# Scores of two branches as three fp32r passes over heads turned in pairs

## What was changed

In branches B and D, the transposes take two heads at a time (128 channels) into four banks. ScalarE writes the rounded (fp32r) part of each, scaled, and VectorE then the remainder. `q_hi` and `q_lo` share memory with `oT_hi` and `oT_lo`; `kT` of branches A and C now lies in `proj[0]`. A score is three fp32r passes and at least 256 columns wide. Branch D writes its normed q and k densely in pairs. Two small loads bring D's gains for both halves of the partitions. The second buffer of expert rows moves into `kn`, and the last of the eight start-up weight pieces goes to the slot of the third.

```diff
@@ -45,6 +45,7 @@
 SCALE = [HD ** -0.5, HD ** -0.5, C_QK ** -0.5, HD ** -0.5]
 ROWS = [HD + 2, HD, C_QK, HD]
 A, B, C, D = range(4)
+SPLIT = (B, D)
 BLOCKS = SEQ * 2 // P + N_EXP - 1
 ADA_CHUNKS = 48
 ADA_FIRST = 16
@@ -235,7 +236,9 @@
         qn = sb("qn", [P, NT, HEADS, C_QK])
         kn = sb("kn", [P, NT, HEADS, C_QK])
         qT = sb("qT", [P, HEADS, SEQ])
-        kT = sb("kT", [P, HEADS, SEQ])
+        k_hi = sb("k_hi", [P, 2, SEQ], F32R)
+        k_lo = sb("k_lo", [P, 2, SEQ], F32R)
+        gain2 = sb("gain2", [P, DEPTH, 2])
         gate = sb("gate", [P, NT, D_MODEL])
         merged = sb("merged", [P, NT, D_MODEL])
         logit = [sb(f"logit{i}", [P, 512]) for i in range(3)]
@@ -275,7 +278,7 @@
         w_tok = sb("w_tok", [P, 2, NT])
         x_rows = nc.dram_tensor("x_rows", (BLOCKS * P, D_MODEL), F32).ap()
         y_rows = nc.dram_tensor("y_rows", (BLOCKS * P, D_MODEL), F32).ap()
-        x_blk = [a[:].rearrange("p h c -> p (h c)")[:, 0:D_MODEL] for a in (qT, kT)]
+        x_blk = [qT[:].rearrange("p h c -> p (h c)")[:, 0:D_MODEL], kn[:].rearrange("p t h d -> p (t h d)")[:, 0:D_MODEL]]
         y_blk = [a[:].rearrange("p t c -> p (t c)") for a in val]
         g_bc = proj[0][:].rearrange("p t c -> p (t c)")[:, 0:D_MODEL]
         g_mix = tmp_x = proj[0][:].rearrange("p t c -> p (t c)")[:, D_MODEL:2 * D_MODEL]
@@ -289,11 +292,11 @@
             bank[name] = ctx.enter_context(nc.psum_tensor(name, [P, 512], F32))
 
 
-        flat2 = [a[:].rearrange("p a c -> p (a c)") for a in (aux, gate, merged, proj[0], proj[1], qT, kT)]
+        flat2 = [a[:].rearrange("p a c -> p (a c)") for a in (aux, gate, merged, proj[0], proj[1], qT)]
         raw_slots = [raw[0], raw[1], flat2[0]] + [f[:, i:i + 2048] for f in flat2[1:3] for i in (0, 2048)] + flat2[3:]
         raw_slots += [raw[1][:, 0:1024], raw[1][:, 1024:2048]]
         HALVES = len(raw_slots) - 2, len(raw_slots) - 1
-        EXPERT_SLOTS, START_SLOTS = 7, (0, 1, 2, 3, 7, 8, 9, 10)
+        EXPERT_SLOTS, START_SLOTS = 7, (0, 1, 2, 3, 7, 8, 9, 2)
         slot_of, before = [], []
         for q, (kind, l, what) in enumerate(pieces):
             if kind == "ada":
@@ -309,11 +312,17 @@
             slot_of.append(s)
             whole = s if s not in HALVES else whole
 
+
+        q_hi, q_lo, kT = oT_hi, oT_lo, proj[0]
         ident = const[:, K_ID:K_ID + P]
         ones = const[:, K_ONE:K_ONE + P]
         tri = const[:, K_TRI:K_TRI + P]
         kn_flat = kn[:].rearrange("p t h d -> p (t h d)")
         o_sb = qn[:].rearrange("p t h d -> p (t h d)")[:, 0:NT * 256].rearrange("p (t c) -> p t c", t=NT)
+
+        def pair_rows(isk):
+
+            return (qn, kn)[isk][:].rearrange("p t h d -> p (t h d)")[:, 0:NT * 256].rearrange("p (t c) -> p t c", t=NT)
 
         def col(l, i, rows=P):
             return cols[0:rows, l, i:i + 1]
@@ -407,6 +416,10 @@
         def mask_tail(b):
             return const[:, (K_CAUSAL, K_STRICT, K_CHUNK)[b]:][:, 0:P]
 
+        def turns(b):
+
+            return HEADS if b in SPLIT else 2 * HEADS
+
         UNITS = [(h, t) for h in range(HEADS) for t in range(NT)]
         block = ctx.enter_context(nc.Block())
 
@@ -544,20 +557,37 @@
                         pe.wait_ge(*af(f"pj{t}_free", ("qk", l, b, t)))
                 else:
                     pe.wait_ge(*af(*qk_ready(l, b)))
+                if b in SPLIT:
+                    for n in range(turns(b)):
+                        name = f"pj{n % 4}"
+                        dst = open_bank(name, ("qkT", l, b, n))
+                        c0 = P * (n // 2)
+                        for t in range(NT):
+                            src = proj[1][:, t, n % 2 * 256 + c0:][:, 0:P] if b == B else pair_rows(n % 2)[:, t, c0:c0 + P]
+                            mm = nc.tensor.transpose(dst[:, t * P:(t + 1) * P], src, ident)
+                        mm.then_inc(*ev(name + "_full", ("qkT", l, b, n)))
+                    return
                 for n, (h, isk) in enumerate([(h, i) for h in range(HEADS) for i in range(2)]):
                     name = f"pj{n % 4}"
                     dst = open_bank(name, ("qkT", l, b, n))
                     for t in range(NT):
-                        if b == B:
-                            src = proj[b % 2][:, t, isk * 256 + h * HD:isk * 256 + (h + 1) * HD]
-                        else:
-                            src = (kn if isk else qn)[:, t, h, 0:ROWS[b]]
+                        src = (kn if isk else qn)[:, t, h, 0:ROWS[b]]
                         mm = nc.tensor.transpose(dst[0:ROWS[b], t * P:(t + 1) * P], src, ident)
                     mm.then_inc(*ev(name + "_full", ("qkT", l, b, n)))
 
             def scores(l, b, u):
                 h, t = UNITS[u]
                 w = (t + 1) * P
+                if b in SPLIT:
+                    if t == 0 and h % 2 == 0:
+                        for n in (h, h + 1):
+                            pe.wait_ge(*af(f"pj{n % 4}_free", ("qkT", l, b, n)))
+                    r, pair, wide = slice(h % 2 * HD, (h % 2 + 1) * HD), h // 2, max(w, 256)
+                    dst = open_bank(f"sc{u % 2}", (l, b, u))
+                    q = q_hi[r, pair, t * P:(t + 1) * P], q_lo[r, pair, t * P:(t + 1) * P]
+                    three(dst[:, 0:wide], q, (k_hi[r, pair, 0:wide], k_lo[r, pair, 0:wide]), True, True).then_inc(
+                        *ev(f"sc{u % 2}_full", (l, b, u)))
+                    return
                 if t == 0:
                     for n in (2 * h, 2 * h + 1):
                         pe.wait_ge(*af(f"pj{n % 4}_free", ("qkT", l, b, n)))
@@ -932,7 +962,7 @@
                     table(EXP_LN_SET)
                 if b == C and i in at[0:2]:
                     if i == at[0]:
-                        act.wait_ge(*af("pj3_full", ("qkT", l, C, 2 * HEADS - 1)))
+                        act.wait_ge(*af("pj3_full", ("qkT", l, C, turns(C) - 1)))
                     else:
                         act.wait_ge(*af("d_variance", (l, 0)))
                     c0 = 256 * (i == at[1])
@@ -977,6 +1007,13 @@
                     high_until(q + 3)
 
             def turn_k(l, b):
+                if b in SPLIT:
+                    for n in range(turns(b)):
+                        act.wait_ge(*af(f"pj{n % 4}_full", ("qkT", l, b, n)))
+                        scale = (SCALE[b], 1.0)[n % 2] if b == B else gain2[:, l, n % 2:n % 2 + 1]
+                        nc.scalar.activation((q_hi, k_hi)[n % 2][:, n // 2, :], bank[f"pj{n % 4}"][:], ACT.Copy,
+                                             scale=scale).then_inc(*ev("qk_high", (l, b, n)))
+                    return
                 for h in range(HEADS):
                     n = 2 * h + 1
                     act.wait_ge(*af(f"pj{n % 4}_full", ("qkT", l, b, n)))
@@ -1129,13 +1166,15 @@
                             with if_used(cnt, act, used, j - 1, compute=False):
                                 act.dma_start(y_rows[(j - 1) * P:j * P, :], y).then_inc(*ev(f"y_stored{(j - 1) % 2}", (l, j - 1), 16))
 
-            small = [(const, inp["consts"]), (cols, inp["cols"]), (pos_i, inp["pos"]),
-                     (fb, bass.AP(tensor=inp["forget_b"].tensor, offset=0, ap=[[0, P], [HEADS, DEPTH], [1, HEADS]])),
-                     (rw, inp["router_w"].rearrange("(k p) e -> p k e", p=P)),
-                     (rb, bass.AP(tensor=inp["router_b"].tensor, offset=0, ap=[[0, P], [1, N_EXP]])),
-                     (x, inp["x"].rearrange("(t p) c -> p t c", p=P))]
+            small = [(const[:], inp["consts"]), (cols[:], inp["cols"]), (pos_i[:], inp["pos"]),
+                     (fb[:], bass.AP(tensor=inp["forget_b"].tensor, offset=0, ap=[[0, P], [HEADS, DEPTH], [1, HEADS]])),
+                     (rw[:], inp["router_w"].rearrange("(k p) e -> p k e", p=P)),
+                     (rb[:], bass.AP(tensor=inp["router_b"].tensor, offset=0, ap=[[0, P], [1, N_EXP]])),
+                     (gain2[0:HD], inp["cols"][0:HD, :, COL_Q[D]:COL_K[D] + 1]),
+                     (gain2[HD:P], inp["cols"][0:HD, :, COL_Q[D]:COL_K[D] + 1]),
+                     (x[:], inp["x"].rearrange("(t p) c -> p t c", p=P))]
             for i, (dst, src) in enumerate(small):
-                act.dma_start(dst[:], src).then_inc(*(ev if i == len(small) - 1 else part)("small_loaded", 0, 16))
+                act.dma_start(dst, src).then_inc(*(ev if i == len(small) - 1 else part)("small_loaded", 0, 16))
             act.wait_ge(*af("c_loaded", 0))
             nc.scalar.activation(cond[:], cond[:], ACT.Silu).then_inc(*ev("cond_ready", 0))
             act.wait_ge(*af("small_loaded", 0))
@@ -1147,6 +1186,7 @@
                     act.wait_ge(*af("angles", 0))
                     nc.scalar.activation(sinb[:], trig[:, 0], ACT.Sin).then_inc(*ev("sines", 0))
                     nc.scalar.activation(cosb[:], trig[:, 0], ACT.Sin, scale=0.5).then_inc(*ev("sines", 1))
+                    act.wait_ge(*af("gain_scaled", 0))
                 project(l, A)
                 for b in range(4):
```

(13 more changed lines are left out.)

## The computation

```python
SEQ, D_MODEL, DEPTH, HEAD_DIM = 512, 1024, 2, 64
# branch b, per head, in blocks of 128 queries over keys [0, end)
s = jnp.einsum('bqhd,bkhd->bhqk', q[:, q0:end], k[:, :end])
z = s * HEAD_DIM ** -0.5
strict = s_idx < t_idx
log_keep = jnp.where(strict, jax.nn.log_sigmoid(-z), 0.0)
after = lax.cumsum(log_keep, axis=3, reverse=True) - log_keep
w = jnp.where(strict, jnp.exp(jax.nn.log_sigmoid(z) + after), 0.0)
o = w @ v
# branch d, q and k after rms_norm with the gains chunk_q_g, chunk_k_g
s = jnp.einsum('bnqhd,bnkhd->bnhqk', qc, kb) * d ** -0.5
w = jax.nn.softmax(jnp.where(valid, s + bias, NEG_INF), axis=-1)
o = w @ v
# all branches
merged = sum(sigmoid(G_b) * (o_b @ w_branch[b]) for b in range(4))
x = x + g_m * (merged @ w_out)
```

## Where the time went without the edit

| | before |
|---|---|
| three runs | 1910.55, 1909.23, 1902.54 us |
| median | 1909.23 us |
| span of the profiled execution | 1906.8 us |
| mean granted TensorE clock | 0.925 of full speed |
| TensorE busy | 1636.0 us, 86% |
| VectorE busy | 1133.2 us, 59% |
| ScalarE busy | 728.8 us, 38% |
| GpSimd busy | 790.0 us, 41% |
| score line L565 on TensorE | 256 records, 104.8 us |
| chain that ended last | TensorE 52%, VectorE 25%, DMA 6%, GpSimd 5%; line L565 4% |

### One profiled run, no edit

One profiled execution on the slowest core, in us unless ns is written; L12 is line 12 of the kernel. 1 busy time (PEld: TensorE's weight loads), 2 busy tenths in 40 slices (PEclk: granted clock), 3 DMA queues, 4 the chain that ended last, 5 costly groups with the idle time before them and its releaser, 6 DMA issues.

```text
span 1906.8 us, 23730 instructions
## 1 busy us (share of the span) xinstructions
PE 1636.0 (86%) x8880; PEld 1368.7 (72%) x8880; DVE 1133.2 (59%) x1867; ACT 728.8 (38%) x995; POOL 790.0 (41%) x291
## 2 busy tenths in 40 slices
PE   5899987799999967999559998789989997889992
PEld 5787765677777757888448877566877776778881
DVE  5326468656666575777451444766565567567773
ACT  1333243334332332667233324443333224256660
POOL 2335343344655424344334434315536353335442
PEclk9999998899999988999769998989989999889996
DMA  8245352246543108899442323223323221789994
GB/s 277 67 133 177 115 164 90 79 140 194 171 147 122 67 23 316 295 383 382 152 153 89 110 80 100 67 69 108 113 89 111 89 69 43 251 286 382 383 352 156
DMA packets 248930, 314.31 MB, mean 165 GB/s; under 512 B 8161, under 2 KB 196193, under 8 KB 248801
## 3 DMA queue, kind: packets, MB, share of 16 engines
q1 hardware_dynamic: 231568, 255.38, 40.9%
q10 hardware_dynamic: 12080, 38.34, 5.2%
q0 software_dynamic: 5152, 18.88, 2.8%
HBM read 268.53 MB, written 44.04 MB: 164 GB/s over the span
## 4 chain that ended last, share of the span: by engine, by line
PE 52%; DVE 25%; DMA 6%; POOL 5%; issue 4%; ACT 4%; SPq 3%; ACTq 0%; DVEq 0%; POOLq 0%
PE pj L427 13%; PE pj L428 12%; PE pj L429 12%; PE ov L581 4%; PE sc L565 4%; DVE hT_lo L1598 3%; SPq L1912 2%; ACT hT_hi L867 2%; POOL w_lo L1762 2%; DVE ada_part L1231 2%; DMA raw<-in_w_in 2%; PE tr L573 2%; PE pj L555 2%; POOL merged L1790 2%; DVE aux L1414 1%
## 5 line engine op out<-in xcount | busy, mean ns | idle before, releaser
L427 PE MATMUL pj<-w_hi,hT_hi 128*128 128x256 f32 (+3 forms) x1744 | 621.6, 356 | 40.5 <-DVE hT_lo L1640 18.1
L1762 POOL TENSOR_TENSOR w_lo<-raw,w_hi 128x2048 fp32r<-128x2048 f32 (+2 forms) x85 | 392.4, 4617 | 557.4 <-ACT w_hi L867 557.3
L428 PE MATMUL pj<-w_lo,hT_hi 128*128 128x256 f32 (+3 forms) x1744 | 599.4, 344 | 0.0
L429 PE MATMUL pj<-w_hi,hT_lo 128*128 128x256 f32 (+3 forms) x1744 | 599.2, 344 | 0.0
L427 PEld LDWEIGHTS pj<-w_hi,hT_hi 128*128 128x128 f32 x1744 | 340.3, 195 | 99.0 <-issue 30.3
L429 PEld LDWEIGHTS pj<-w_hi,hT_lo 128*128 128x128 f32 x1744 | 338.7, 194 | 37.5
L428 PEld LDWEIGHTS pj<-w_lo,hT_hi 128*128 128x128 f32 x1744 | 339.7, 195 | 32.2 <-issue 0.5
L867 ACT ACTIVATE w_hi<-raw 128x2048 fp32r<-128x2048 f32 (+2 forms) x94 | 178.3, 1896 | 224.1 <-PE pj L429 162.4
L1756 POOL TENSOR_TENSOR raw<-raw,cond 128x1024 f32<-128x1024 f32 x80 | 152.3, 1909 | 161.1 <-DMA raw<-in_w_ada 161.1
L1231 DVE TENSOR_REDUCE ada_part<-raw 128x128 f32<-128x1024 f32 x80 | 157.8, 1973 | 1.5 <-POOL raw L1756 1.4
L581 PE MATMUL ov<-val,probT 128*128 128x64 f32 x640 | 102.4, 295 | 39.8 <-DVE probT L1426 32.2
(11 more groups left out here) (298 smaller groups left out, 2609.9 us busy)
## 6 DMA issues: line engine op xcount, KB each, us to landing
raw<-in_w_in SPq DMA_DIRECT2D x48, 1024.0 KB, 6.2
raw<-in_w_ada SPq DMA_DIRECT2D x80, 512.0 KB, 4.0
y_rows<-val ACTq DMA_DIRECT2D x34, 512.0 KB, 6.7
x_rows<-mask SPq DMA_DIRECT2D x23, 512.0 KB, 8.0
gate<-in_e_up SPq DMA_DIRECT2D x11, 1024.0 KB, 13.9
gate<-in_e_gate SPq DMA_DIRECT2D x11, 1024.0 KB, 13.0
merged<-in_e_down SPq DMA_DIRECT2D x11, 1024.0 KB, 11.2
merged<-in_e_up SPq DMA_DIRECT2D x10, 1024.0 KB, 12.6
```

The source lines that it names most:

```text
L427: nc.tensor.matmul(dst, sta[0], mov[0], start=first, stop=False)
L428: nc.tensor.matmul(dst, sta[0], mov[1], start=False, stop=False)
L429: return nc.tensor.matmul(dst, sta[1], mov[0], start=False, stop=final)
L1762: nc.gpsimd.tensor_tensor(wlo(p), raws(p), whi(p).bitcast(F32), ALU.subtract).then_inc(*ev("w_low_by_pool", p))
```

## On the chip

Change in run time: -0.34%.

| | before | after |
|---|---|---|
| median of 10 runs | 1908.8 us (1902.54 to 1912.04) | 1900.22 us (1895.49 to 1903.76) |
| ratio, 95% interval | | 0.9966 [0.9951, 0.9982] |
| span of the profiled execution | 1906.8 us | 1901.7 us |
| mean granted TensorE clock | 0.925 | 0.927 |
| TensorE busy | 1636.0 us | 1627.4 us |

The change makes the kernel faster by 0.34%, 6.5 us by the ratio (3.4 to 9.4 us by its interval); the medians differ by 8.6 us. A second measurement gave 0.9943 [0.9925, 0.9960], 1899.06 against 1908.44 us, 10.9 us by the ratio (7.6 to 14.3); the two intervals overlap at 7.6 to 9.4 us. The forecast was 14 to 16 us, with a range of 1885 to 1906 us, in which the median lies.

What follows compares the result with a forecast made beforehand. TensorE was taken to bound branch four, a serial chain branch two. Savings of 8 to 10, 3 to 4 and 2.5 us summed to 14 to 16 us off 1909.23 us: about 1895 us, range 1885 to 1906.

Steps and rivals of the forecast that it cites:

- the place where the work is bound: TensorE bounds the kernel where branch four acts: in layer 0's stage busy 72.97 of 76 us at clock 0.97.
- what three fp32r passes cost: Branch four scores: three 512-column passes take 0.69 us, a head saves about 1.0 us, two stages 8 to 10 us.
- The size of the plain score: A plain fp32 score counts as two records: 1.12 us at 512 columns, next work 1.05 us after the former.
- Branch two: 512-column scores fall from 2.07 to about 1.4 us at the lower clock; 3 to 4 us saved for both layers.
- The turning of heads: Half of 32 transposes remain, first score waits about 3 us; 0.6 us saved a stage, 2.5 us in four.
- The moved tiles: They cost nothing; the last start-up weight waits for a tile read out at nearly its former load's issue moment.
- The way in which it could have been slower: Narrow passes cost nearly 0.23 us each; rounding chain delays every stage 2 us; adds some 8 us, 1917 us; slower 0.05.

## Review

### Why the prediction was wrong

The direction was right, and so was the place where the work is bound; the size was not. The change was forecast to save 14 to 16 us and saved 6.5 us in one measurement (3.4 to 9.4) and 10.9 us in the other (7.6 to 14.3), 8.6 and 9.4 us by the medians. The time of 1900.22 us lies inside the stated range of 1885 to 1906 us, but the saving is about half of the forecast one.

**The step that failed: what three fp32r passes cost.** The prediction took the distance between two passes in a long run of them, 0.23 us for 512 columns, times three, and let that shrink in proportion to the columns, down to 0.35 us at 256. The plain scores it had right, at 0.41 to 1.05 us. That made 1.0 us saved for each head of four scores, 4 to 5 us in each stage of branch four, 8 to 10 us for both. In the trace, from the start of a score to the start of the next work, a plain score takes 0.42, 0.63, 0.84 and 1.05 us for 128 to 512 columns, which is 0.21 us for each 128 columns and 0.20 us besides; three passes take 0.55, 0.55, 0.72 and 0.89 us, with the same 0.20 us besides. The sum of a head falls from 2.94 to 2.71 us: 0.23 us. The narrowest score, widened from 128 to 256 columns, even grew by 0.13 us. The prediction had the 0.20 us in its own number, in the 1.05 us of the plain score, and counted it as saved. The sixteen units of branch four took 78.69 and 77.46 us before, in layers 0 and 1 (clock 0.98 and 0.99). The changed kernel took 77.03 and 76.18 us in one profile (both at 1.00), 1.7 and 1.3 us less, and 77.07 and 77.74 us in the other (1.00 and 0.97), 1.6 us less and 0.3 us more. With the clock equal it is less: a kernel with plain scores in branch four had its stage of layer 0 at 77.99 us with clock 1.00, 0.92 and 0.96 us over the changed kernel's. Those are the slots alone, four heads of 0.23 us; the rest is clock. **That is the main cause of the small gain: the passes save 0.23 us a head and not 1.0.** With heads in pairs but plain fp32 scores the kernel took 1900.74 us, the full change 1899.06 us on the same chip: 1.7 us by the medians of four overlapping runs each.

**Where the fixed cost comes from.** Most of it comes from a change of rows. A score contracts over the 64 rows of one head, and every matmul around it over 128. With the scores contracted over all 128 rows of the pair (each then is the sum of two heads) the slots fell to 0.44, 0.44, 0.61 and 0.78 us and the matmul ahead gave way 0.12 us sooner. The stage of branch four in layer 1 went from 76.18 to 72.20 us, both at clock 1.00: 4.0 us, where the three passes had saved 1.3 us. In layer 0 it went from 77.03 to 75.20 us, at 0.99 against 1.00 and with 0.7 us more of waiting. The scores of 66 rows in the kernel before show the same: 0.914 us for 512 columns against 1.053 us for 64 rows. The Trainium skill, TensorEngine Tiling (Array Packing), Key Properties, says that changing the tiling mode drains TensorE; a cost of that kind is what the traces show, with 0.23 us for each visit to 64 rows. The change kept all 16 visits of each stage. Of the 0.20 us in the slot, 0.06 us (plain) to 0.10 us (three passes) stay without the change of rows, as the scores of 66 and 128 rows show. With a single pass for each score, the two with remainders left out, a 512-column score still took 0.43 us, 0.20 us over its columns.

**The size of the plain score was right.** Without the fixed part its 512 columns take 0.84 us, 3.7 times the 0.23 us of one rounded pass, and three passes take 0.68 us: 0.16 us are saved of 1.05. The Trainium skill, FP8 and Floating Point Precision, TensorE Precision Notes, has true fp32 as four passes, and the trace comes near it with 3.7. By that page three passes in place of four would save a quarter, 0.21 us of 0.84 us, an estimate.

**Branch two.** The prediction gave it 3 to 4 us for cheaper scores at the lower clock level. A 512-column score at half clock did fall from 2.00 to 1.58 us, where about 1.4 us had been forecast, but no gain of the units as a whole can be seen. In layer 0 they took 116.8, 117.1 and 116.2 us in three profiles with plain scores, and 115.0, 115.7 and 123.0 us in three with three passes; in layer 1 112.5, 111.3 and 113.8 against 112.3, 113.2 and 113.7 us. TensorE waits there for VectorE's transposed probabilities, 25.3 us in 110, so work taken from it mostly turns into waiting. And in three of five profiles with rounded passes, none of three with plain scores, the stage of layer 0 came out at 121 to 123 us with a granted clock of 0.79 to 0.83 instead of 0.84 to 0.86: with one pass for each score it took 121.14 us at 0.79, and the whole kernel only 2.6 us less than the changed one, though branch four alone had given 6 us. The Trainium skill, TensorE: Matmul & The Clock Gate, HAM oscillation, describes how stretches of idle TensorE bring the clock down and slow what follows; the windows agree as far as the clock and the time go together: the same instructions took 115.0 us with 32.4 us of them at half clock and 123.0 us with 47.9 us, and half of the 15.5 us between is 7.8 of the 8.0 us of difference. Whether the lighter scores cause the lower clock or it falls so by chance was not isolated. The runs that were timed point the same way for the single pass (mean granted clock 0.9245 in four runs, 0.928 with three passes), and no more than that.

**The turning of heads.** Half the transposes, with the first score waiting for two roundings and a remainder, were expected to save 0.6 us a stage, 2.5 us in all. It is 0.92 us in branch two and 0.71 us in branch four, 3.3 us in all: right, and a little low. It is the largest single term of the gain that the traces show.

**The moved tiles** were called free. With the moves alone the kernel had a ratio of 0.9995 [0.9980, 1.0011]: right. With branch two alone changed on top, 1904.04 us against 1907.85 us.

**The way in which it could have been slower** named passes that cost nearly a full 0.23 us at 256 columns and a turning that delays each stage by 2 us. Neither came: the middle pass of 256 columns takes 0.12 us, and the turning got shorter. But the fixed 0.20 us had the effect feared of the narrow passes.

**What stays open.** The terms that the traces show add up to about 6.3 us at the clocks that they had (3.3 for the turning, 3.0 for the units of branch four), and to 5.1 us with the clock equal (3.3 and 1.8). The two measurements have 6.5 and 10.9 us, and with plain scores on paired heads 8.0 us (5.0 to 11.3) were gained where 3.3 us can be placed. With the moves alone nothing was gained. So some 1 to 6 us of the gain can't be placed in any stage, and that the time fell inside the stated range is partly luck. The granted clock is one candidate: in the second measurement it was 0.924 on average in the runs before, 0.928 in those of the changed kernel and 0.927 with plain scores on paired heads, and 0.004 of 1900 us is up to 8 us, an estimate. But with the moves alone it rose as well, from 0.925 to 0.9275, and the time stayed. What the clock gave is not settled.

### What to carry to other kernels

Price an operation that stands alone between others from its own slot, start to the next start, at two sizes: what is left at zero columns stays when the columns get cheaper. On TensorE look whether neighbours contract over another group of rows; here the change of rows cost 0.23 us a score, as much as three passes in place of fp32 saved in a whole head, so a layout that keeps all matmuls at 128 rows might have been the larger gain. It was not built: the kernel with 128 rows mixes two heads in each score, and what keeping them apart would cost is not measured. In a stage where TensorE waits for another engine, count little for lighter matmuls. And compare a stage at equal clock: here the clock made 0.9 us look like 1.7 us in one profile and like a loss of 0.3 us in another stage.

### What the runs showed of the hardware

- A matmul of 64 rows between matmuls of 128 rows costs 0.09 to 0.12 us ahead of it and 0.11 to 0.14 us in it, measured for plain fp32 (against 66 rows) and for three fp32r passes (against 128 rows). One of 66 or 96 rows does not: 0.914 us for 512 columns, against 1.053 us.
- Three fp32r passes of 256 columns take 0.55 us with 64 rows and 0.44 us with 128; inside a group a pass takes 0.12, 0.17 and 0.23 us for 256, 384 and 512 columns.
- The same instructions of branch two took 114.99 us at a mean granted clock of 0.86 and 122.99 us at 0.81 in two profiles.
- A group of three fp32r passes of 512 columns behind plain transposes has its second pass 0.31 to 0.32 us after the first and the third 0.23 us after the second, with 128 rows throughout.
